# Mixer steps moved against the dense tiles in the first block of a two-block network

**Profile.** How to read it: one execution, slowest core, us unless ns; L and a number is a source line. 1 busy time by engine, 2 the same in 40 slices (tenths; PEclk the granted TensorE clock), 3 DMA queues, 4 the chain that set the end, 5 groups by cost and what they waited for, 6 DMA issues and landing times. The chain is left out here.

```text
span 3756.8 us, 31829 instructions
## 1 busy us (share of the span) xinstructions
PE 3063.4 (82%) x11511; PEld 2138.9 (57%) x11511; DVE 1936.6 (52%) x2240; ACT 1084.5 (29%) x1705; POOL 2444.9 (65%) x1132
## 2 busy tenths in 40 slices
PE   8889979999977665665555776568999998999997
PEld 1577858788865442221222232227888886887876
DVE  0588973640225668999776667761127521211121
ACT  1211125434431111111122111114445444444433
POOL 0234455568844445777777778857767686888876
PEclk9899989999989787778777888778999999999999
DMA  9687853336546889999999999995545455566544
GB/s 332 211 294 285 296 172 120 119 116 224 189 158 269 363 360 425 427 427 424 422 425 427 426 426 425 427 382 181 172 150 194 135 183 176 190 195 198 192 155 145
DMA packets 313807, 1017.87 MB, mean 271 GB/s; under 512 B 20681, under 2 KB 23461, under 8 KB 245821
## 3 DMA queue, kind: packets, MB, share of 16 engines
q1 hardware_dynamic: 233200, 465.09, 36.5%
q0 software_dynamic: 73728, 536.90, 34.0%
q10 hardware_dynamic: 6732, 13.96, 1.3%
HBM read 1011.66 MB, written 4.23 MB: 270 GB/s over the span
## 5 line engine op out<-in xcount | busy, mean ns | idle before, releaser
L1580 PE MATMUL banks<-up_rows,pick_diagonal 128*128 128x512 f32 x1024 | 682.0, 828 | 486.4 <-DMA up_rows<-peer_up,picked_experts 456.7
L596 POOL TENSOR_TENSOR in_weights_lo<-weight_ring,in_weights_hi 128x1024 fp32r<-128x1024 f32 x240 | 587.1, 2455 | 334.3 <-ACT in_weights_hi L589 333.7
L1580 PEld LDWEIGHTS banks<-up_rows,pick_diagonal 128*128 128x128 f32 x1024 | 264.7, 270 | 882.1 <-issue 829.4
L1845 DVE CUSTOM_DVE_ANT_0 down_rows<-down_rows,h_tokens 128x2048 f32<-128x2048 f32 x256 | 585.1, 2291 | 243.6 <-DMA down_rows<-peer_down,picked_experts 237.1
L1507 POOL DMA_INDIRECT up_rows<-peer_up,picked_experts x256 | 490.2, 1915 | 305.1 <-PE banks L1580 141.0
L596 POOL TENSOR_TENSOR merge_weights_lo<-weight_ring,merge_weights_hi 128x1024 fp32r<-128x1024 f32 x208 | 500.4, 2408 | 120.2 <-ACT merge_weights_hi L589 119.9
L1501 POOL DMA_INDIRECT down_rows<-peer_down,picked_experts x256 | 463.7, 1811 | 167.4 <-DVE picked_experts L1785 85.9
L596 POOL TENSOR_TENSOR block_weights_lo<-weight_ring,block_weights_hi 128x1024 fp32r<-128x1024 f32 x160 | 396.3, 2488 | 171.7 <-ACT block_weights_hi L589 171.5
L589 ACT ACTIVATE in_weights_hi<-weight_ring 128x1024 fp32r<-128x1024 f32 x240 | 252.8, 1058 | 535.5 <-PE banks L457 292.5
L1804 DVE SCALAR_TENSOR_TENSOR expert_sum<-up_rows,pick_share,expert_sum 128x2048 f32<-128x2048 f32 x125 | 293.9, 2351 | 81.2 <-ACT pick_share L1678 77.4
L1675 ACT ACTIVATE pick_gelu<-pick_dots 128x2 f32<-128x2 f32 x128 | 26.0, 203 | 1062.3 <-DVE pick_dots L1845 1062.3
(11 more groups left out here) (478 smaller groups left out, 5091.2 us busy)
## 6 DMA issues: line engine op xcount, KB each, us to landing
weight_ring<-w_in SPq DMA_DIRECT2D x232, 1024.0 KB, 5.0
cond_ring<-w_ada SPq DMA_DIRECT2D x64, 1024.0 KB, 5.1
weight_ring<-w_ada SPq DMA_DIRECT2D x32, 1024.0 KB, 5.0
weight_ring<-w_out SPq DMA_DIRECT2D x32, 1024.0 KB, 5.0
weight_ring<-peer_query SPq DMA_DIRECT2D x16, 1024.0 KB, 12.1
weight_ring<-w_ret_out SPq DMA_DIRECT2D x8, 1024.0 KB, 5.0
weight_ring<-w_mlstm_out SPq DMA_DIRECT2D x8, 1024.0 KB, 4.9
weight_ring<-w_mem_kv SPq DMA_DIRECT2D x8, 1024.0 KB, 16.0
```

Of the source, the lines that this page charges most:

```text
L596: pool.tensor_tensor(self.lo[:, at], ring.tile[:, slot, h * self.HALF:(h + 1) * self.HALF], self.hi[:, at], ALU.subtract).then_inc(ring.us ...
L1580: mm = pe.matmul(ps[:, 4 + b], diag[:, G % 2], up[:, p % ROWS, b * CG:(b + 1) * CG], start=(G % PER_TB == 0), stop=(G % PER_TB == PER_TB - ...
L1845: dve.tensor_tensor_reduce(down[:, p % ROWS], down[:, p % ROWS], h2[:, G // PER_TB], 1.0, 0.0, ALU.mult, ALU.add, dots[:, p:p + 1]).then_i ...
```

**Starting point.**

| | us |
|---|---|
| time, median of 3 runs (lowest to highest) | 3759.61 (3756.66 to 3764.12) |
| the profiled execution: its time | 3758.54 |
| the profiled execution: its span | 3756.8 |
| first dense product of the phase / last | 527.7 / 1089.9 |
| a dense tile's products alone (574.27 to 579.80) | 5.5 |
| GpSimd's low part of half a tile, mean within 525 to 916 | 2.5 |

**Reference program.**

```python
shift, scale, gate = split(silu(c) @ w_ada + b_ada)        # also for the context
rq, rk, rv, rg, mq, mk, mv, mo, mg, gr, gm = split(modulate(x, norm1_g, shift, scale) @ w_in)
yr = retention(rotary(rq), rotary(rk) * DK**-0.5, rv)      # 8 heads, both directions, state from the context
q, k = silu(conv3(mq)), silu(conv3(mk)) * DK**-0.5         # centred convolution over three tokens
ym = mlstm(q, k, mv, input_gates, log_sigmoid(forget_gates))  # 4 heads, both directions
y_r, y_m = head_norm(yr) * silu(rg), head_norm(ym) * sigmoid(mo)
merged = sigmoid(gr) * (y_r @ w_ret_out) + sigmoid(gm) * (y_m @ w_mlstm_out)
x = x + gate * (merged @ w_out)
```

**Change tried.** The states and the eight transposes of queries and keys move from tiles 3 to 5 to tiles 7 to 9, the retention heads from 6 to 13 to 10 to 17, the gate sums from 15 to 18, the retention norm from 15 to 20, the convolutions from 17 to 19 (four per tile) to 21 to 24 (three per tile), and the mLSTM from 20 to 25. The first column group is written out at tile 6, not 4. On VectorE a tile's convolutions now come ahead of the retention norm's step and of the gates, which move to tiles 23 and 24 (before: 17 and 21).

```diff
--- before.py
+++ after.py
@@ -727,7 +727,7 @@
         convs = [(lat, MQ + h * P, h, qT[:, h]) for h in range(H)]
         convs += [(lat, MK + h * P, H + h, kT[:, h, 0:T]) for h in range(H)]
         convs += [(cxt, 1536 + h * P, H + h, kT[:, h, T:2 * T]) for h in range(H)]
-        PER_SLOT = 4
+        PER_SLOT = 3
 
 
         y_hi, y_lo = y_split_at[:, 0], y_split_at[:, 1]
@@ -740,15 +740,19 @@
         FILLS = KB // 2
 
 
-        HEAD_AT = [6 + h for h in range(R_HEADS)]
-        R_NORM = HEAD_AT[-1] + 2
-        LF_AT, SUM_AT, CONV_AT = 8, R_NORM, R_NORM + 2
-        T0 = CONV_AT + 3
+        STATE_AT = 7
+        TURN_AT = [STATE_AT + t for t in (0, 0, 1, 1, 2, 2, 2, 2)]
+        HEAD_AT = [STATE_AT + 3 + h for h in range(R_HEADS)]
+        LF_AT, SUM_AT = HEAD_AT[2], HEAD_AT[-1] + 1
+        R_NORM = SUM_AT + 2
+        CONV_AT = R_NORM + 1
+        T0 = CONV_AT + len(convs) // PER_SLOT
         M_NORM = T0 + R + 2
-        R_GATED = [SLOTS * (3 + 1 + i) + 1 for i in range(2)]
+        R_GATED = [R_NORM + 3 + i for i in range(2)]
         M_GATED = M_NORM + 3
         Y_AT = M_GATED + 1
-        assert R_NORM + 2 <= R_GATED[0] and Y_AT + FILLS // 2 < SLOTS * Y0
+        columns_at = lambda g: SLOTS * (g + 1) + (2 if g == 0 else 0)
+        assert R_GATED[1] < columns_at(7) and Y_AT + FILLS // 2 < SLOTS * Y0
         turn_bank = (X, Y, X, Y, V, U, X, Y)
         m_fill_at = lambda f: SLOTS * (Y0 + f // 2 + 1) + 1
         fill_bank = lambda f: 4 + f % 4
@@ -925,7 +929,8 @@
                     pe.wait_ge(conv_ready, i // PER_SLOT * PER_SLOT)
                 src, col, _, _ = convs[i]
                 for tb in range(TB):
-                    tr = pe.transpose(ps[:, X + i % PER_SLOT // 2, i % 2 * T + tb * P:i % 2 * T + (tb + 1) * P], src[:, tb, col:col + P], e.ident[:])
+                    at = i % PER_SLOT % 2 * T + tb * P
+                    tr = pe.transpose(ps[:, X + i % PER_SLOT // 2, at:at + P], src[:, tb, col:col + P], e.ident[:])
                 tr.then_inc(conv_in, 1)
 
             def max_row(n):
@@ -986,15 +991,10 @@
 
             pe.sem_inc(split.free, split.free_after(0))
             for m in range(SLOTS_ALL):
-                if m == 3:
+                if m == STATE_AT:
                     states()
-                    turn_qk(0)
-                    turn_qk(1)
-                if m == 4:
-                    turn_qk(2)
-                    turn_qk(3)
-                if m == 5:
-                    for f in range(4, 8):
+                for f in range(8):
+                    if m == TURN_AT[f]:
                         turn_qk(f)
                 for h in range(R_HEADS):
                     if m == HEAD_AT[h] + 1:
@@ -1061,19 +1061,20 @@
             for m in range(SLOTS_ALL):
                 if m + 1 < SLOTS_ALL:
                     split.write_hi(act, ring, ((m + 1) % SLOTS, base + (m + 1) // SLOTS), m + 1)
-                if m % SLOTS == 0 and 1 <= m // SLOTS <= N_COLS:
-                    columns(m // SLOTS - 1)
+                for g in range(N_COLS):
+                    if m == columns_at(g):
+                        columns(g)
                 if m == 0:
                     log_sigmoid_on_scalar(act, ls_sems, 1, ru, rw, lg)
                 if m == 1:
                     act.wait_ge(expo_ready, 1)
                     act.activation(dec, dec, ACT.Exp).then_inc(dec_ready, 1)
                 for f in range(8):
-                    if m == (3, 3, 4, 4, 5, 5, 5, 5)[f]:
+                    if m == TURN_AT[f]:
                         act.wait_ge(turn_done, f + 1)
                         act.activation(turned[:, f].rearrange("p a t -> p (a t)"), ps[:, turn_bank[f]], ACT.Copy,
                                        scale=R_DK ** -0.5 if f in (2, 3) else 1.0).then_inc(turn_out, 1)
-                if m == 4:
+                if m == STATE_AT + 1:
                     act.wait_ge(state_done, 1)
                     act.activation(state, ps[:, V:V + 2].rearrange("p b (h e) -> p (b h) e", e=R_DV), ACT.Copy).then_inc(state_out, 1)
                 for h in range(R_HEADS):
@@ -1212,10 +1213,11 @@
 
             def conv(i):
                 _, _, r, dst = convs[i]
-                dve.wait_ge(conv_in, i // 2 * 2 + 2)
+                dve.wait_ge(conv_in, (i // PER_SLOT + 1) * PER_SLOT)
                 if i == 0:
                     dve.wait_ge(y_done, R_HEADS)
-                x = ps[:, X + i % PER_SLOT // 2, i % 2 * T:(i % 2 + 1) * T]
+                at = i % PER_SLOT % 2 * T
+                x = ps[:, X + i % PER_SLOT // 2, at:at + T]
                 tap = [e.cols_b[:, 32 + 8 * j + r:33 + 8 * j + r] for j in range(3)]
                 step(dve.tensor_scalar(dst, x, tap[1], None, ALU.mult))
                 step(dve.scalar_tensor_tensor(dst[:, 1:T], x[:, 0:T - 1], tap[0], dst[:, 1:T], ALU.mult, ALU.add))
@@ -1314,6 +1316,9 @@
                     running_max()
                 if m == SUM_AT + 2:
                     floors()
+                for i in range(len(convs)):
+                    if m == CONV_AT + i // PER_SLOT:
+                        conv(i)
                 if m == R_NORM:
                     dve.wait_ge(y_out, R_HEADS)
                     centre(by_head(ret_y, R_HEADS), r_stat, R_DV)
@@ -1326,9 +1331,6 @@
                         dve.wait_ge(cols_out, (3 + i + 1) * TB)
                         gate = lat[:, :, RG + i * CG:RG + (i + 1) * CG]
                         dve.tensor_tensor(gate, gate, ret_y[:, :, i * CG:(i + 1) * CG], ALU.mult).then_inc(normed, 1)
-                for i in range(len(convs)):
-                    if m == CONV_AT + i // PER_SLOT:
-                        conv(i)
                 for n in range(R):
                     if m == T0 + n + 1:
                         weigh(n)
```

**Forecast.** TensorE was taken to bound the first block's phase almost throughout, so only its idle and slow-clock time could be won: 10.5 (first wait) + 2.5 (clock behind it) + 6.5 (convolutions) = 19.5 us, so 3740 us, range 3732 to 3750.

**Outcome.** Change in run time: -0.43%.

Seven runs of each kernel on the same chip: 3744.51 us after the change (3742.53 to 3750.95), 3762.67 us before (3756.66 to 3768.99). The ratio is 0.9957, with a 95% interval of 0.9945 to 0.9969: 16 us faster by the ratio, between 12 and 21 (the two medians alone differ by 18.2). The profiled execution after the change took 3744.3 us, with a span of 3742.5 us.

What follows compares the result with a forecast made beforehand.

Steps and rivals of the forecast that it cites:

- 4 us of wait remain: Ahead of the states product: key decay ends near 572.5 us, TensorE ready at 568.3; 10.5 of 14.6 us won.
- 2 to 3 us more because a short wait should leave the clock up: At the states product, run in 6.1 us at clock 0.58 before: faster clock behind the shorter wait, summed as 2.5 us.
- The convolutions' idle time: First block's convolutions in rounds of three: three or four waits of 1 to 2 us, 4.5 in all, replacing 8.6.
- About 2.5 us back from the clock: Around the convolutions, 45 us at mean clock 0.89 before: about 2.5 us won, part of the 6.5 us there.
- 14.6 us of idle time: TensorE, first block: 10.5 us won ahead of the states product, and convolution waits cut from 8.6 to 4.5 us.
- 5 us of clock: First block's slow-clock time won: 2.5 us at the states product and about 2.5 us around the convolutions.
- The slower way: First block: first wait stays whole, ScalarE's square root delays weight splits at four tiles; about 3775 us, chance of slower 0.04.

**Why the prediction was right in sum, and where a step missed.**

The forecast was 3740 us, 19.5 us faster; measured were 16 us (ratio 0.9957), to 3744.5 us, within its range of 3732 to 3750.

**The main cause** of the gain is TensorE's idle time in the first block's phase, which fell by 15.3 us: 14.64 to 5.49 ahead of the states product (32 small products that need VectorE's last rotary and decay steps), 8.6 to 2.0 around the convolutions, and the other way, 0.63 to 1.05, at one dense tile later. The phase became 14.0 us shorter. The two parts of the change are independent: with everything moved four tiles later but in the old order, the kernel was 8.6 us faster (ratio 0.9968 to 0.9986) and the convolutions' wait stayed at 7.8 us; with only the new order of gate sums, norm and convolutions, it was 4.9 us faster (0.9978 to 0.9996) and the first wait stayed at 14.7 us.

**Four dense tiles do not fill a hole of 14.6 us, though they are 22 us of work** (forecast: 4 us of wait remain, since VectorE gets in one step per GpSimd step): right in mechanism, but the wait that remained was 5.49 us, 1.5 more than forecast. With GpSimd's low parts of five weight tiles nearly left out, the rotary steps took 0.69 us instead of 2.7 to 2.9, and the wait was gone: the contention is shown, not only argued. Before the change the hole was no longer than 14.6 us because TensorE's own wait stopped GpSimd (at 553.7) and so sped VectorE up, from 2.71 to 0.69 us a step. One dense tile more ahead of the states product confirms it: its GpSimd work slowed the four decay steps from 2.49 to 6.84 us together and shortened the wait by only 1.2 us. The page "SBUF — State Buffer" of the Trainium skill, section "Who interferes with whom", has a VectorE instruction with two SBUF inputs contend with a GpSimd instruction that reads SBUF; the trace agrees, with 2.77 us per step in place of 0.69.

**"2 to 3 us more because a short wait should leave the clock up": this step failed.** Behind a wait of 5.49 us the states product took 6.4 us (mean granted clock 0.56, where 1 is full speed and 0.5 the lower level), as after the long wait (6.3 us at 0.58). With no wait it took 3.73 us at 1.00. So the 2.5 us of the forecast stayed on the table. With one dense tile more and a wait of 4.28 us it took 5.46 us at 0.69: 0.9 us came back.

**The convolutions' idle time** (forecast: 4.5 us left of 8.6): better than forecast, 2.0 us left. The first round of three ran on VectorE before the variance, and TensorE waited 0.9 us at one later round only, plus 1.0 us at two tiles whose weights ScalarE split late. That the idle time as a whole came out near the forecast, 15.3 us against 14.6, is in part luck: the first wait was 1.5 us worse and these 2.5 us better.

**"About 2.5 us back from the clock" there: mis-sized.** In the rows of windows below, the stretch and its length come first, then the busy us of PE, PEld, DVE, ACT and POOL, then the granted clock. After the change the clock around the convolutions is 0.94 over 29 us; the window behind the hole before was

```profile
690.10:712.00 21.90, 21.86 (x91) 17.50 (x91) 14.88 (x30) 16.04 (x23) 14.33 (x6) 0.87 0.34 113
```

With two levels, full and half speed, that is 3.5 us of slow time (29 x 0.06 x 2) against 5.7 (21.9 x 0.13 x 2), or, as an estimate from these two windows, 1.1 us won, half of the difference. It was lost again a little earlier. These windows are the gate sums and the tile behind them, before:

```profile
657.00:661.50 4.50, 4.50 (x42) 4.50 (x41) 0.00 (x0) 1.06 (x1) 3.38 (x2) 1.00 0.65 248
661.50:668.50 7.00, 7.00 (x25) 5.53 (x25) 5.04 (x5) 1.77 (x1) 0.00 (x0) 0.76 0.47 151
```

and after:

```profile
662.30:667.70 5.40, 5.40 (x43) 5.40 (x41) 0.00 (x0) 0.38 (x1) 2.34 (x1) 0.82 0.32 90
667.70:675.50 7.80, 7.80 (x25) 6.08 (x26) 0.39 (x2) 1.06 (x1) 1.39 (x1) 0.69 0.19 72
```

The same products take 13.2 us (5.4 + 7.8) instead of 11.5 (4.5 + 7.0), since the clock falls sooner and stays low longer. That is 1.7 us lost. The loss belongs to the new order. With everything four tiles later in the old order, the gate sums and the products that follow the tile behind them (start and duration) are

```profile
666.20 4.52 PE L905 MATMUL banks<-mixer_space 128*128 128x4 f32 x40
...
677.73 0.60 PE L913 MATMUL banks<-identity,mixer_space 128*8 128x128 f32 x4
```

which is 11.5 us from start to start; with only the new order they are

```profile
649.28 5.55 PE L906 MATMUL banks<-mixer_space 128*128 128x4 f32 x40
...
662.45 0.60 PE L914 MATMUL banks<-identity,mixer_space 128*8 128x128 f32 x4
```

and that is 13.2 us, as after the whole change. In the new order the gate sums follow directly on the small products of the last retention head, where a dense tile stood between them before; that this is the reason was not tried. Over the phase the clock gave nothing back: idle time fell by 15.3 us and the length by 14.0. The forecast had 14.6 us of idle time and 5 us of clock; 15.3 of the first were measured, and nothing of the second.

**The slower way** (ScalarE held by the square root behind the convolutions): seen in small. ScalarE waited 2.65 us for the variance, and TensorE 0.2 and 0.8 us for weights split late.

**What to carry to other kernels.**

When TensorE waits for a chain on VectorE, first ask what the wait stops: here it stopped GpSimd, and VectorE's steps ran four times as fast in the hole (0.69 us) as they did when it was filled with tiles that GpSimd must prepare (2.77 us). Filling a wait with work of the busiest engine is worth less than its length if that work needs the engine that slows the chain: 22 us of dense tiles took 9.1 us off the wait. And a wait that is cut to a third need not give back the slow clock behind it: here a wait of 5.5 us still cost the product 2.6 us, one of 4.3 us cost it 1.7, and only with no wait was the clock won whole. A new order has a price of its own as well: count the slow clock in the stretches that it puts together, here 1.7 us at the gate sums.

**What the runs showed of the hardware.**

- GpSimd and VectorE took turns one for one: with both always ready, ten GpSimd steps took 27.66 us (2.77 each, where one by itself took 2.40) and the VectorE steps between them 2.7 to 2.9 us each (0.69 by itself). VectorE is slowed fourfold, GpSimd by a seventh, so the cost falls on the engine with the short steps.
- The clock after a wait: behind 5.49 us of idle time the states product ran at a mean of 0.56 over its 6.2 us; behind 4.28 us it ran at 0.69 over 5.5 us, with the wait itself still at 1.00. A mean of 0.56 is the lower level, 1.2 GHz, for about nine tenths of the stretch, and 0.69 for some three fifths of it. The dense products behind it ran at 1.00 (2.4 GHz) in both.
- The clock also fell without any wait, in and behind the gate sums, about 40 products of four columns each: to a mean of 0.76 over the 7.0 us behind them before the change, and of 0.69 over the 7.8 us behind them after it, with TensorE's record busy throughout.
